# Making the up products of 64 expert chunks inside the experts' stage of a PEER layer, with its buffers in idle token halves

**Profile.** How to read it: one execution, slowest core, us unless ns; L and a number is a source line. 1 busy time by engine, 2 the same in 40 slices (tenths; PEclk the granted TensorE clock), 3 DMA queues, 4 the chain that set the end, 5 groups by cost and what they waited for, 6 DMA issues and landing times. The chain is left out here.

```text
span 5117.3 us, 51193 instructions
## 1 busy us (share of the span) xinstructions
PE 3885.3 (76%) x17580; PEld 2782.2 (54%) x17580; DVE 2988.2 (58%) x5772; ACT 1491.8 (29%) x2141; POOL 1624.3 (32%) x1206
## 2 busy tenths in 40 slices
PE   2899898798866977696877877865667666667886
PEld 1666565577655766585656666643334333334553
DVE  5666666112344322597887884556666677667555
ACT  3444443333332123212655562211111111111111
POOL 0000000000001000002323326877777777676442
PEclk9899897899887988798988999987888888888997
DMA  3000000577843346102244529989999999999996
GB/s 126 19 23 21 23 23 7 193 256 270 286 169 120 115 143 226 50 33 79 97 143 154 165 84 331 329 302 383 385 382 377 388 383 383 380 383 372 342 343 229
DMA packets 381259, 1089.10 MB, mean 213 GB/s; under 512 B 35728, under 2 KB 101648, under 8 KB 377872
## 3 DMA queue, kind: packets, MB, share of 16 engines
q0 software_dynamic: 153216, 566.30, 29.5%
q1 hardware_dynamic: 184656, 400.92, 22.5%
q10 hardware_dynamic: 43200, 119.56, 6.2%
HBM read 920.96 MB, written 165.68 MB: 212 GB/s over the span
## 5 line engine op out<-in xcount | busy, mean ns | idle before, releaser
L381 PE MATMUL psum<-act_hi,v_hi 128*128 128x512 f32 x1024 | 480.4, 469 | 431.1 <-DVE v_lo L2224 338.3
L2129 POOL DMA_INDIRECT ex_v_rows<-peer_v_dram,expert_of x512 | 629.5, 1230 | 418.8 <-PE psum L2265 282.7
L2190 DVE CUSTOM_DVE_ANT_0 ex_u_rows<-ex_u_rows,ex_rows 128x1024 f32<-128x1024 f32 x368 | 446.9, 1215 | 399.5 <-DMA ex_u_rows<-u_rows_scratch,expert_at 399.5
L381 PEld LDWEIGHTS psum<-act_hi,v_hi 128*128 128x128 f32 x1024 | 215.7, 211 | 723.8 <-issue 523.4
L381 PE MATMUL psum<-in_hi 128*128 128x512 f32 x1024 | 430.7, 421 | 158.5 <-ACT sc_gelu_t L1930 103.2
L1765 POOL TENSOR_TENSOR in_lo<-sc_u_raw,in_hi 128x1024 fp32r<-128x1024 f32 x128 | 322.7, 2522 | 510.0 <-ACT in_hi L1922 509.3
L2119 POOL DMA_INDIRECT ex_u_rows<-u_rows_scratch,expert_at x368 | 440.8, 1198 | 125.1 <-issue 111.6
L2145 ACT ACTIVATE act_hi<-g 128x512 fp32r<-128x512 f32 x128 | 80.7, 631 | 1355.8 <-DVE g L2210 1318.5
L1035 POOL DMA_DIRECT2D gates_ada<-w_adaT_dram x16 | 8.7, 542 | 1434.7 <-PEq L520 932.9
L2197 DVE TENSOR_TENSOR y<-y,psum 128x512 f32<-128x512 f32 x512 | 347.9, 680 | 155.2 <-PE psum L383 150.4
L382 PE MATMUL psum<-act_lo,v_hi 128*128 128x512 f32 x1024 | 436.7, 426 | 0.0
(11 more groups left out here) (343 smaller groups left out, 8586.0 us busy)
## 6 DMA issues: line engine op xcount, KB each, us to landing
sc_u_raw<-peer_uT_dram SPq DMA_DIRECT2D x128, 512.0 KB
v_raw<-peer_v_dram SPq DMA_DIRECT2D x128, 512.0 KB
front_r_in<-peer_uT_dram SPq DMA_DIRECT2D x96, 512.0 KB, 4.3
u_rows_scratch<-front_r_out ACTq DMA_DIRECT2D x96, 512.0 KB, 3.7
hidden_scratch<-sc_gelu_t ACTq DMA_DIRECT2D x128, 256.0 KB
route_scratch<-sc_stage SPq DMA_DIRECT2D x32, 1024.0 KB
g<-route_scratch SPq DMA_DIRECT2D x128, 256.0 KB
h<-hidden_scratch SPq DMA_DIRECT2D x128, 256.0 KB
```

The source lines that it names most:

```text
L381: pe.matmul(out, w_hi, x_hi, start=start, stop=False)
L2129: pool.indirect_dma_start(v_rows[:, r * LANES + lane], None, every_v, bass.IndirectOffsetOnAxis(ap=expert_of[:, m // 32, t:t + 1], axis=0) ...
L2190: dve.tensor_tensor_reduce(out=u_rows[:, r], in0=u_rows[:, r], in1=rows[:, b % 2], scale=1.0, scalar=0.0, op0=ALU.mult, op1=ALU.add, accum ...
```

**Starting point.**

| | before |
|---|---|
| median of 3 runs | 5117.2 us (5115.53 to 5119.13) |
| profiled execution | 5119.01 us, span 5117.3 us |
| mean granted TensorE clock | 0.882 |
| TensorE busy | 3885.3 us (76%) |
| VectorE busy | 2988.2 us (58%) |
| ScalarE busy | 1491.8 us (29%) |
| GpSimd busy | 1624.3 us (32%) |
| DMA | 1089.10 MB, mean 213 GB/s |

**Task.**

```python
def peer(h, w_q, sub_keys, exp_u, exp_v):
    B, S, D = h.shape
    q = (h @ w_q).reshape(B, S, PEER_HEADS, 2, PEER_HALF)
    s = jnp.einsum('bshtd,htnd->bshtn', q, sub_keys).astype(jnp.float32)
    s_top, i_top = lax.top_k(s, PEER_TOPK)
    ...
    def block(args):
        xb, ib, gb = args
        u = exp_u[ib]
        a = jax.nn.gelu(jnp.einsum('td,ted->te', xb, u)) * gb
        return jnp.einsum('te,ted->td', a, exp_v[ib])
...
        h = rms_norm(x, g_pre_mix[l]) * (1.0 + sc1) + sh1
        p = h @ w_in[l]
        ...
        mix = (gate_a * y_attn + gate_g * y_gmlp) @ w_out[l]
        x = x + gt1 * rms_norm(mix, g_post_mix[l])

        h2 = rms_norm(x, g_pre_ffn[l]) * (1.0 + sc2) + sh2
        y = peer(h2, w_peer_q[l], peer_sub_keys[l], peer_u[l], peer_v[l])
        x = x + gt2 * rms_norm(y, g_post_ffn[l])
    return x
```

**Change tried.** Sixty-four of the 128 chunks keep their up product in the routing stage (8 in each of the four rounds, 32 behind them), and the first 160 dot steps instead of 144 are done there. The other 64 up products are made in the experts' stage, within the first 88 chunks: their transposed `U` is loaded there (512 KB a chunk), split by ScalarE and GpSimd, multiplied by TensorE between the down products, and the gelu result is used at once, without a store and a load of 256 KB each. For this the dense tokens' `h2` stays on chip. Buffers move into halves of the token tensors that nobody reads any more: `act_hi`, `act_lo`, `u_hi`, `u_lo` into `h2_hi` and `h2_lo`, and `rows`, `u_raw`, `v_raw` into the sparse half of `y`. So three of the four sparse blocks of `y` go to memory and come back at the end of the stage; the spread gates take half the room and are filled in two parts; one buffer of token rows is left instead of two; and PSUM bank 7 holds the up product.

```diff
-EARLY_DOTS = 144
+EARLY_DOTS = 160
+EARLY_UPS = 64
...
-            self.h_scr = self.scratch("hidden_scratch", [KEYS, P, HALF])
+            self.h_scr = self.scratch("hidden_scratch", [EARLY_UPS, P, HALF])
             self.route_scr = self.scratch("route_scratch", [KEYS, P, HALF])
             self.h2_scr = self.scratch("token_rows_scratch", [NG, P, D])
             self.u_rows = self.scratch("u_rows_scratch", [KEYS, P, D])
+            self.y_scr = self.scratch("y_scratch", [NG - 1, P, KT, P])
...
-            y = self.sb(c, "y", [P, KT, T])
-            self.experts(y, *lists)
-            self.stage_end()
-            far.close()
+                y = far.enter_context(nc.sbuf_tensor("y", [P, KT, T], F32, side="right"))
+                self.experts(hi, lo, y, *lists)
+                self.stage_end()
...
-        PER_BLOCK = 20
+        PER_BLOCK = 8
         AHEAD = 6
         UNITS = KT * (PER_BLOCK - AHEAD) // GROUPS
-        C = KEYS
+        C = EARLY_UPS
...
-    def experts(self, y, expert_at, expert_of, weight_of, dots):
+    def experts(self, h2_hi, h2_lo, y, expert_at, expert_of, weight_of, dots):
...
+        SPAN = SEG // 2
         DOTS = P // SEG
         DOT_CHUNKS = (NG * P - EARLY_DOTS) // DOTS
+        DOT_PAIRS = DOT_CHUNKS // 2
+        FUSED = C - EARLY_UPS
         LANES = 4
         U_RING, V_RING = 4, 2
+        chunk_of, up_at, up_of = [], [], {}
+        for pair in range(C // 2):
+            twice = (pair + 1) * (FUSED - DOT_PAIRS) // DOT_PAIRS > pair * (FUSED - DOT_PAIRS) // DOT_PAIRS
+            for i in range(2):
+                j = 2 * pair + i
+                if pair < DOT_PAIRS and (i == 1 or twice):
+                    up_of[j] = len(up_at)
+                    chunk_of.append(EARLY_UPS + len(up_at))
+                    up_at.append(j)
+                else:
+                    chunk_of.append(j - len(up_at))
+        assert len(up_at) == FUSED and sorted(chunk_of) == list(range(C))
+        h_loads = [0, 0]
+        h_count = []
+        for j in range(C):
+            h_loads[j % 2] += j not in up_of
+            h_count.append(h_loads[j % 2])
...
-            v_raw = self.sb(c, "v_raw", [P, 2, D])
             v_hi = self.sb(c, "v_hi", [P, 4, D], F32R)
             v_lo = self.sb(c, "v_lo", [P, 4, D], F32R)
             g = self.sb(c, "g", [P, 2, HALF])
             h = self.sb(c, "h", [P, 2, HALF])
-            act_hi = self.sb(c, "act_hi", [P, 4, HALF], F32R)
-            act_lo = self.sb(c, "act_lo", [P, 4, HALF], F32R)
-            rows = self.sb(c, "ex_rows", [P, 2, D])
             u_rows = self.sb(c, "ex_u_rows", [P, U_RING, D])
             v_rows = self.sb(c, "ex_v_rows", [P, V_RING * LANES, D])
             curve = self.sb(c, "ex_curve", [P, P])
-            spread = self.sb(c, "ex_spread", [P, (P + 1) * 32])
+            gates_t = self.sb(c, "ex_gates_t", [P, P])
+            spread = self.sb(c, "ex_spread", [P, (LANES * SPAN + 1) * 32])
             row = self.sb(c, "ex_row", [P, D])
-            gate_t = ps[:, 6, 0:P]
+            u_hi = [h2_hi[:, 2 * r:2 * r + 2, HALF:T] for r in range(2)]
+            u_lo = [h2_lo[:, 2 * r:2 * r + 2, HALF:T] for r in range(2)]
+            act_hi = [h2_hi[:, 4 + r, HALF:T] for r in range(4)]
+            act_lo = [h2_lo[:, 4 + r, HALF:T] for r in range(4)]
+            rows = y[:, 0:2, HALF:T]
+            u_raw = y[:, 2:4, HALF:T]
+            v_raw = [y[:, 4 + 2 * s:6 + 2 * s, HALF:T] for s in range(2)]
+            halves = lambda w: w.rearrange("p (h n) -> p h n", h=2)
+            gate_ps = ps[:, 6, 0:P]
+            turn_ps = ps[:, 6]
+            hid = ps[:, 7]
             row_ps = ps[:, 4:6].rearrange("p b t -> p (b t)")
-            turn_ps = ps[:, 6:8].rearrange("p b t -> p (b t)")
             on = 31
             with nc.Block() as block:
                 @block.sync
                 def _(sp):
-                    for g2 in range(1, 3):
-                        sp.dma_start(rows[:, g2 % 2], self.h2_scr[g2]).then_inc(rows_loaded[g2 % 2], 16)
+                    def load_u(i):
+                        if i >= FUSED:
+                            return
+                        if i:
+                            sp.wait_ge(u_split, i)
+                        sp.dma_start(u_raw, a["peer_uT"][EARLY_UPS + i].rearrange("p (h n) -> p h n", h=2)).then_inc(u_loaded, 16)
+                    load_u(0)
+                    sp.dma_start(rows, self.h2_scr[1].rearrange("p (h n) -> p h n", h=2)).then_inc(rows_loaded, 16)
                     for j in range(C):
                         s = j % 2
-                        if j == SEG:
-                            sp.wait_ge(dotted, 2 * P - EARLY_DOTS)
-                            sp.dma_start(rows[:, 1], self.h2_scr[3]).then_inc(rows_loaded[1], 16)
                         if j >= 2:
                             sp.wait_ge(a_split, j - 1)
-                        sp.dma_start(g[:, s], self.route_scr[j]).then_inc(g_loaded[s], 16)
-                        sp.dma_start(h[:, s], self.h_scr[j]).then_inc(h_loaded[s], 16)
+                        sp.dma_start(g[:, s], self.route_scr[chunk_of[j]]).then_inc(g_loaded[s], 16)
+                        if j not in up_of:
+                            sp.dma_start(h[:, s], self.h_scr[chunk_of[j]]).then_inc(h_loaded[s], 16)
                         if j >= 2:
                             sp.wait_ge(v_split, j - 1)
-                        sp.dma_start(v_raw[:, s], a["peer_v"][j]).then_inc(v_loaded[s], 16)
+                        sp.dma_start(v_raw[s], a["peer_v"][chunk_of[j]].rearrange("p (h n) -> p h n", h=2)).then_inc(v_loaded[s], 16)
+                        if j == 0:
+                            load_u(1)
+                            load_u(2)
+                        if j - 2 in up_of:
+                            load_u(up_of[j - 2] + 3)
+                    sp.wait_ge(v_split, C)
+                    sp.wait_ge(u_split, FUSED)
+                    sp.wait_ge(dotted, NG * P - EARLY_DOTS)
+                    sp.wait_ge(y_stored, 16 * (NG - 1))
+                    for b in range(NG - 1):
+                        sp.dma_start(y[:, :, HALF + b * P:HALF + (b + 1) * P], self.y_scr[b]).then_inc(y_back, 16)
+                    sp.wait_ge(y_back, 16 * (NG - 1))
                 @block.gpsimd
                 def _(pool):
...
                         if i >= U_RING:
                             pool.wait_ge(dotted, i - U_RING + 1)
+                        if n % P == U_RING - 1 and n // P > 1:
+                            pool.dma_start(rows, self.h2_scr[n // P].rearrange("p (h n) -> p h n", h=2)).then_inc(next_rows_loaded, 16)
                         pool.indirect_dma_start(u_rows[:, r], None, every_u,
                                                 bass.IndirectOffsetOnAxis(ap=expert_at[:, n // P, n % P:n % P + 1], axis=0)).then_inc(u_got[r], 16)
...
                             t = lane * 32 + m % 32
                             pool.indirect_dma_start(v_rows[:, r * LANES + lane], None, every_v,
                                                     bass.IndirectOffsetOnAxis(ap=expert_of[:, m // 32, t:t + 1], axis=0)).then_inc(v_got[r], 16)
+                    def split_low(i):
+                        if i >= FUSED:
+                            return
+                        pool.wait_ge(u_hi_done, i + 1)
+                        pool.tensor_tensor(u_lo[i % 2], u_raw, u_hi[i % 2].bitcast(F32), ALU.subtract).then_inc(u_split, 1)
+                    for i in range(2):
+                        split_low(i)
                     for j in range(C):
+                        if j in up_of:
+                            split_low(up_of[j] + 2)
                         if j < DOT_CHUNKS:
                             for i in range(DOTS):
                                 fetch_u(EARLY_DOTS + j * DOTS + i)
...
                 @block.scalar
                 def _(act):
+                    def split(i):
+                        if i >= FUSED:
+                            return
+                        act.wait_ge(u_loaded, 16 * (i + 1))
+                        if i >= 2:
+                            act.wait_ge(hidden, i - 1)
+                        act.activation(u_hi[i % 2], u_raw, ACT.Copy).then_inc(u_hi_done, 1)
+                    def bend(j):
+                        i = up_of[j]
+                        act.wait_ge(hidden, i + 1)
+                        if j >= 2:
+                            act.wait_ge(weighted, j - 1)
+                        act.activation(h[:, j % 2], hid, ACT.Gelu_apprx_tanh).then_inc(gelu_done, 1)
+                        split(i + 2)
                     def parts(j):
                         s, ring = j % 2, j % 4
                         if j >= 4:
                             act.wait_ge(summed, KT * (j // 2 - 1))
                         act.wait_ge(weighted, j + 1)
-                        act.activation(act_hi[:, ring], g[:, s], ACT.Copy).then_inc(a_hi_done, 1)
```

(134 more changed lines are left out.)

8 lines of the change are left out of this document (5 added, 3 removed).

**After the run.** The kernel now needs 7.2% more time.

| | before | after |
|---|---|---|
| median | 5118.16 us (4 runs) | 5489.49 us (4 runs, 5476.93 to 5495.74) |
| ratio | | 1.0721, 95% interval 1.0701 to 1.0742 |
| profiled span | 5117.3 us | 5487.9 us |
| first dot step of the experts' stage starts | 3460.5 us | 3365.8 us |
| last dot step starts | 4718.9 us | 5053.3 us |

The change is 7.2% slower. The three stretches of the table add up to it: the routing stage gives back 94.7 us, the stretch of the dot steps grows from 1258.4 to 1687.5 us (+429.1), and what lies behind it grows by 36.2 us; -94.7 + 429.1 + 36.2 = 370.6 us, the difference of the spans. So one stretch holds the loss, although it has 16 dot steps less. The routing stage's 94.7 us are themselves a difference.

The account below looks back on a forecast made before the run. The prediction took VectorE to bound the routing rounds and the DMA engines the experts' stage. Its terms, -85 + 45 + 15 + 10, gave -15 us, with -25 judged likelier: 5,092 us, between 5,015 and 5,175.

Parts of the forecast that it names:

- Less work in the routing rounds and behind them: Routing stage: four shorter rounds give 60 us, the tail behind them 25 us; together 85 us less.
- with fewer stores a better rate: Tail of the routing stage: 117 MB against 121 MB and a better DMA rate, 25 us less.
- The added bytes and the extra chunks without dots: Experts' stage: 11.5 MB more, 30 us; with four more chunks without dots to cover them, about 45 us.
- starts, row reloads and the return of `y`: Experts' stage: first up products, reloading rows and bringing back y add 15 us.
- TensorE has room for the up products: Experts' stage: 64 up products of 6 us raise TensorE to about 1,150 of 1,245 us.
- I allow 10 us for DMA gaps: Experts' stage: GpSimd's 64 subtractions ahead of gathers and adds waiting behind ups cost 10 us.
- sentence on the other side: Experts' stage: inserted ups delay gathers, DMA idles 2 us per chunk, 128 us, ending near 5,200 us; slower overall 0.33.
- Two rivals: Follow-up explanations for the experts' stage: up products hold TensorE; moved buffers' 2 KB pieces and added bytes slow DMA.

**Why the prediction was wrong.**

The forecast was 5,092 us, between 5,015 and 5,175. The changed kernel takes 5489.5 us against 5118.2 us, 7.2% more, because the order of instructions in the in-order queues ties the row gathers to the new up products in two loops of waits, and the DMA engines, which set the pace of this stage before, stand idle for a fifth of it: 0.78 of the time busy at 280 GB/s, where it had been 0.99 at 382 GB/s. Three moves in the queues, with the same work, buffers and bytes, take that away: GpSimd's subtraction of a chunk's `U` goes behind the chunk's gathers instead of ahead of them, GpSimd issues the next load of `U` as soon as the buffer is free, and TensorE's up products go behind its mixing matmuls. The kernel then takes 5088.2 us, 401 us less and 0.5% under the kernel before, which took 5110.7 us beside it (ratio 0.9949, 0.9931 to 0.9967). It is called the repaired kernel below.

- **Less work in the routing rounds and behind them: forecast 85 us. Right in sum, and partly by luck.** The first dot step of the experts' stage starts 94.7 us earlier, but the two parts missed in opposite ways. The rounds were to give 60 us, since VectorE's busy time in them would stay; they end 126.4 us earlier, and from their start to their end VectorE is busy 509.0 us (2372 to 2946 us after) instead of 575.8 us (2374 to 3072 us before), with the same 1,744 instructions. GpSimd does less beside them (busy 86.8 instead of 215.5 us), and the last section has a way in which that can lengthen VectorE's work; no run here tests it in the rounds. The stretch behind the rounds was to give 25 us "with fewer stores a better rate"; it takes 31.7 us longer, at 288 instead of 322 GB/s. Why, no run shows.
- **The added bytes and the extra chunks without dots: forecast 45 us, with 15 us for starts, row reloads and the return of `y`. Right in sum, not in place.** In the repaired kernel, which has the same bytes, the stage from its first dot to the end takes 66.8 us more than before. Behind the dot steps it is 33.0 us, with 14 MB more to move. In the dot steps it is 33.8 us, though they move 478.1 MB where it was 481.7 MB: there the rate fell, from 383 to 370 GB/s, which is about 44 us (an estimate: 478.1 MB at either rate). The prediction had no term for that.
- **TensorE has room for the up products. Right in amount.** The forecast was 1,150 of 1,245 us busy, 0.92. With all up products in the stage it was busy 940 of 1100 us in the repaired kernel, 0.85, and its granted clock rose from 0.85 to 0.93 there. Making only an eighth of their matmuls in a kernel with the first two of the three moves brought the time to 5104 us (one run), no better than moving them.
- **"I allow 10 us for DMA gaps". This step failed.** It was put at a number without following one chunk round its loop. The prediction named the mechanism in its sentence on the other side, GpSimd's in-order queue held by each of the 64 inserted up products, and gave it 2 us each, 128 us. The waits cost 395 us in the dot steps (1687.5 us as changed against 1292.2 us repaired), 6.2 us for each of the 64. That is nearly the whole miss: the repaired kernel comes out 32 us under the kernel before (spans of 5085.3 and 5117.3 us), near the 25 of the forecast, with the parts of the two sums above off both ways.
- **What was overlooked is distance, not load.** A chunk's `U` is loaded into one buffer, and SyncE reloads it only after its wait for VectorE's subtraction of a chunk's `V` (`v_lo`). The load takes 11.6 us, and GpSimd's subtraction that needs it stands in front of the gathers that feed the next dots and so the next `v_lo`. The load is asked for and needed within the same turn: 11.6 us of load, 1.1 of split, 2.5 of subtraction, 4.4 for the gather and 4.2 of short steps are all in line, a turn of 23.9 us against 13.7 us for a chunk before. Moving the subtraction behind the gathers gives 198 us, issuing the load as soon as the buffer is free gives 185 us, both together 229 us, since they open the same loop: GpSimd's wait for ScalarE's split, 237.3 us between 3500 and 4600 us as changed, is gone with either.
- **A second loop was hidden behind the first.** The first up product of a pair of chunks (about 6 us) stood between the two halves of the mixing step that frees a place in the ring of V rows, so it ended 15.4 us after the pair's start instead of 9.6, and GpSimd held the V gathers, with the U gathers behind them. Moving the up products behind the mixing matmuls gives another 172 us (5260.4 to 5088.2 us), and GpSimd's wait for these matmuls falls from 186.7 to 36.8 us in the same stretch.

The Trainium skill, Perfetto Trace Analysis, section Tensor Engine Instruction (MATMUL, LD_WEIGHTS), says that ScalarE, VectorE and GpSimd work strictly first in, first out. The trace agrees: GpSimd stands 9.70 us before the subtraction with four gathers of rows right behind it, though the gathers use nothing of its result.

Two rivals fell as the main cause. The moved buffers or their 2 KB pieces do not make the DMA engines slow by more than a few per cent: they reach 369 GB/s at a share of 0.99 in the repaired kernel, 3% under the 382 GB/s of before. Whether this much is theirs no run shows. TensorE's added work does not cost the bulk: with an eighth of the inserted matmuls, and nothing moved, the kernel still took 5382 us (one run), so 108 of the 371 us hang on it where it stood. What was not run is the move of the up products alone, without the other two, so how the 401 us split by single cause is known only in the order in which the moves were made. Nor was the single buffer of token rows undone; VectorE's two waits for its reload sum to 29.1 us in the changed kernel and 12.6 us in the repaired one.

**What to carry to other kernels.**

Before work is put between the instructions of a stage bound by transfers, follow one turn through every in-order queue: for each new load, count the time from its issue to its first use, and ask which wait stands before the issue and which gathers stand behind the use. Busy shares and bytes did not forecast the time here, because one transfer was asked for and needed within the same turn. If no engine and no queue is full in the profile after, look for a loop; and when one loop is opened and the gain falls short, look for the next one before blaming the hardware. Check the parts of a forecast and not only its sum: here two sums came out near their forecast with parts that had missed in opposite ways.

**What the runs showed of the hardware that was not expected.**

**VectorE stands still while GpSimd subtracts.** In the kernel with the first two of the three moves, VectorE's dots (L2305) and GpSimd's subtraction:

```profile
4136.93 1.21 DVE L2305 CUSTOM_DVE_ANT_1 ex_u_rows<-ex_u_rows,y 128x1024 f32<-128x1024 f32 x1
...
4138.67 3.79 DVE L2305 CUSTOM_DVE_ANT_1 ex_u_rows<-ex_u_rows,y 128x1024 f32<-128x1024 f32 x1
```

```profile
4138.98 2.39 POOL L2190 TENSOR_TENSOR in_lo<-y,in_hi 128x1024 fp32r<-128x1024 f32 x1
```

A dot of 1.21 us takes 3.79 us when GpSimd's 2.39 us subtraction starts 0.3 us after it. The dot ends 1.09 us behind the subtraction, so nearly all of its own 1.2 us comes after it. The longest dot before was 1.30 us, in a stage that had no such subtraction. In the repaired kernel 60 of the 352 dots are lengthened so, and their mean is 1634 ns, where it is 1238 ns as changed, with 3 such dots: moving the subtraction behind the gathers put it beside the dots.

The Trainium skill, SBUF — State Buffer, section SBUF: two separate sides, says that VectorE with two inputs in SBUF and GpSimd hold their shared port pair in turn for a whole instruction, whichever starts first. The trace agrees in size (the dot is longer by 2.58 us). The recorded starts do not settle which was first: in the repaired kernel dots recorded up to 0.41 us ahead of the subtraction still waited; the two that were 0.75 and 0.91 us ahead did not, and there the subtraction took 2.71 and 2.55 us, where its median is 2.40 us.

**The DMA share is only a rough measure of rate.** Over 3500 to 4600 us it reads 0.92 at 325 GB/s with two of the moves and 0.99 at 369 GB/s with the third; before the change the same 0.99 went with 382 GB/s. Divided by the share that is 353, 373 and 386 GB/s. So a digit 9 on the page does not yet show that transfers fill a slice: at 0.92 the rate was 15% under that of before. Why the rate at one share differs no run shows.

**TensorE's clock makes a stall longer than itself.** In the changed kernel, behind 17.23 us of idle time, matmuls follow each other at 0.42 us (4130.59 to 4131.01), and 6 us later at 0.23 us (4136.67 to 4136.90); the windows over the same time grant 0.53 (1.2 GHz nearly throughout), then 1.00 (2.4 GHz). The first twelve matmuls take 5.3 us (4129.60 to 4134.87), the next twelve 2.9 us (4135.87 to 4138.72), so the stall costs another 2.4 us behind it. The granted clock is the third number from the end of a row:

```profile
4111.00:4129.00 18.00, 1.36 (x10) 0.16 (x8) 3.54 (x6) 2.52 (x3) 8.33 (x7) 0.68 0.59 208
4129.00:4135.00 6.00, 5.40 (x16) 3.92 (x20) 6.00 (x11) 0.17 (x1) 5.02 (x4) 0.53 0.97 358
4135.00:4142.00 7.00, 7.00 (x35) 5.12 (x32) 0.44 (x2) 1.76 (x3) 2.81 (x3) 1.00 1.03 412
```
